# Two generator steps instead of one for each state step of the sample's HGRN branch

**Profile.** One profiled execution on the slowest core, in us unless ns is written; L12 is line 12 of the kernel. 1 busy time (PEld: TensorE's weight loads), 2 busy tenths in 40 slices (PEclk: granted clock), 3 DMA queues, 4 the chain that ended last, 5 costly groups with the idle time before them and its releaser, 6 DMA issues.

```text
span 1799.3 us, 33538 instructions; the slowest of 8 cores (1776.9 to 1799.3 us)
## 1 busy us (share of the span) xinstructions
PE 1469.7 (82%) x13424; PEld 734.7 (41%) x13424; DVE 843.8 (47%) x1517; ACT 742.4 (41%) x1354; POOL 47.5 (3%) x92
## 2 busy tenths in 40 slices
PE   3677576788979788998887899978876999988994
PEld 2322366643434344434333445333333454344442
DVE  2456752434265734443568444434674343443232
ACT  3635545124356323354665334346473333314021
POOL 1000000000000000010000000010000000100000
PEclk9767655568979899999999999989998999898997
DMA  9955701145983557544322132244212121352231
GB/s 204 194 177 135 197 28 20 25 123 135 208 207 117 123 122 179 153 176 132 115 94 94 48 115 76 95 160 156 103 38 72 71 95 49 129 213 94 94 141 53
DMA packets 60837, 214.15 MB, mean 119 GB/s; under 512 B 20624, under 2 KB 29200, under 8 KB 44176
## 3 DMA queue, kind: packets, MB, share of 16 engines
q1 hardware_dynamic: 44384, 126.19, 20.6%
q0 software_dynamic: 12272, 58.56, 16.0%
q10 hardware_dynamic: 4032, 27.26, 4.5%
HBM read 198.13 MB, written 48.44 MB: 137 GB/s over the span
## 4 chain that ended last, share of the span: by engine, by line
PE 63%; DVE 14%; ACT 12%; issue 7%; DMA 3%; DVEq 0%; SPq 0%; ACTq 0%; POOL 0%; POOLq 0%
PE ps L1255 14%; PE ps L1239 11%; PE ps L766 5%; PE ps L1163 4%; PE ps L880 3%; PE ps L1217 3%; PE ps L1206 2%; PE ps L977 1%; PE ps L1108 1%; PE ps L1054 1%; PE ps L953 1%; PE ps L858 1%; PE ps L849 1%; PE ps L1043 1%; PE ps L965 1%
## 5 line engine op out<-in xcount | busy, mean ns | idle before, releaser
L1239 PE MATMUL ps<-sb_hT,sb_yring 128*128 128x512 bf16 x1024 | 257.8, 398 | 2.9 <-DVE sb_arx L1790 1.8
L1255 PE MATMUL ps<-sb_yring,sb_ary 128*128 128x512 bf16 x1024 | 247.3, 391 | 4.7 <-DVE sb_arx L1790 4.6
L1924 DVE TENSOR_TENSOR sb_ary<-sb_ary 128x512 bf16<-128x512 f32 x128 | 87.9, 688 | 161.1 <-ACT sb_ary L1586 161.1
L1586 ACT ACTIVATE sb_ary<-ps 128x512 f32<-128x512 f32 x128 | 76.0, 596 | 196.9 <-PE ps L1239 196.5
L1255 PEld LDWEIGHTS ps<-sb_yring,sb_ary 128*128 128x128 bf16 x1024 | 95.7, 100 | 121.3 <-issue 23.9
L1239 PEld LDWEIGHTS ps<-sb_hT,sb_yring 128*128 128x128 bf16 x1024 | 94.5, 101 | 118.7 <-issue 31.4
L1163 PE MATMUL ps<-sb_hT,sb_yring 128*128 128x512 bf16 x512 | 128.6, 401 | 7.8 <-DMA sb_yring<-wbf 3.6
L1898 DVE SCALAR_TENSOR_TENSOR sb_ary<-sb_ary,ps 128x512 f32<-128x512 f32 x64 | 43.9, 686 | 157.9 <-PE ps L1206 146.8
L1935 DVE TENSOR_TENSOR sb_ary<-sb_ary,ps 128x512 f32<-128x512 f32 x64 | 43.9, 687 | 139.7 <-PE ps L1255 139.7
L1790 DVE TENSOR_TENSOR sb_arx<-ps,sb_arx 128x512 bf16<-128x512 f32 x80 | 55.0, 687 | 83.0 <-PE ps L977 82.6
L766 PE MATMUL ps<-sb_hT,sb_xring 128*128 128x512 bf16 x352 | 86.0, 390 | 8.1 <-DMA sh_p<-sb_arx 4.1
(11 more groups left out here) (414 smaller groups left out, 2466.9 us busy)
## 6 DMA issues: line engine op xcount, KB each, us to landing
sb_yring<-wbf SPq DMA_DIRECT2D x54, 1024.0 KB, 4.9
sb_xring<-wbfx ACTq DMA_DIRECT2D x24, 1024.0 KB, 5.8
sb_yring<-wy POOLq DMA_DIRECT2D x18, 1024.0 KB, 11.5
wbf<-sb_yring SPq DMA_DIRECT2D x18, 1024.0 KB, 5.9
sb_yring<-wbf SPq DMA_DIRECT2D x24, 768.0 KB, 6.0
sb_ary<-xp POOLq DMA_DIRECT2D x16, 512.0 KB, 5.8
y_p<-sb_ary POOLq DMA_DIRECT2D x16, 512.0 KB, 5.0
sb_yring<-wy POOLq DMA_DIRECT2D x8, 768.0 KB, 9.3
```

The costliest lines, as they stand in the source:

```text
L1239: m = e.matmul(p, wu[:, k, (fb % 4) * 128:(fb % 4 + 1) * 128], h[:, k, 0:n], start=k == 0, stop=k == 7)
L1255: m = e.matmul(p, M.aT[:, k, i * 128:i * 128 + r], wd[k // 8][:, k % 8, :], start=k == 0, stop=k == 15)
L1586: e.activation(M.rl[s % 2][:, 0:n], pst[next(bank)][:, 0:n], AF.Relu)._wait_ge(*on("up_mm", b, s)).then_inc(*inc("rl", b, s))
L1924: e.tensor_tensor(M.aT[:, s % 16, 0:n], rl, rl, ALU.mult)._wait_ge(*on("rl", b, s)).then_inc(*inc("aT", b, s))
```

**Timings so far.**

- time, median of 3: 1802.52 us (1793.31 to 1803.02)
- profiled execution: 1800.87 us, span 1799.3 us on its slowest core (7)
- spans of the 8 cores: 1776.9 to 1799.3 us
- TensorE busy: 1469.7 us (82%)
- VectorE busy: 843.8 us (47%)
- ScalarE busy: 742.4 us (41%)
- chain that ended last: PE 63%, DVE 14%, ACT 12%, issue 7%, DMA 3%

**Computes.**

```python
def step(S, xs):
    qc, kc, vc, gc = xs
    b = jnp.cumsum(gc, axis=2)
    inter = jnp.einsum('bhtk,bhkv->bhtv', qc * jnp.exp(b), S)
    ...
    intra = jnp.einsum('bhts,bhsv->bhtv', att, vc)
    b_last = b[:, :, -1:, :]
    S_new = S * jnp.exp(b_last[:, :, 0, :, None]) + jnp.einsum(
        'bhsk,bhsv->bhkv', kc * jnp.exp(b_last - b), vc)
    return S_new, inter + intra
```

**Patch.** Each state step of the sample becomes two steps, on all three engines: a first one with the cast (ScalarE) and the masked v (VectorE), in which TensorE has nothing, and a second one with TensorE's products and VectorE's additions and scaling. The rate at which the sample's steps are laid beside block 0's goes from 0.25 to 0.4. By the step counts the four state steps were released behind main steps 17, 21, 25 and 29; now their first halves are released behind 14, 19, 24 and 29 and their second halves behind 17, 22, 27 and 32. No instruction is added or taken away.

```diff
 HGRN_PROJECTIONS = 17
-STATE_RATE, STATE_BEHIND = 0.25, 10
+STATE_RATE, STATE_BEHIND = 0.4, 10
 RWKV_RATE = 0.8
...
             if g.is_s:
                 for j in range(4):
+                    yield
                     e.wait_ge(*on("hst_act.s0b", j))
                     for k in range(16):
                         m = e.matmul(po[:, j, 4 * k:4 * k + 4], B.s0b[:, k, :], B.qtT[:, j, 4 * k:4 * k + 4], start=False, stop=j == 3 and k == 15)
...
                         e.wait_ge(*on("hst_pe.so", j - 1))
                     e.copy(B.s0b[:], B.s0f[j % 2][:])._wait_ge(*on(f"s0f{j % 2}", j)).then_inc(*inc("hst_act.s0b", j))
+                    yield
                     if j == 3:
                         e.wait_ge(*on("hst_pe.so", 3))
                         keep_o(0)
...
                         m = e.tensor_tensor(B.vbd[0:64, :, vh], vj.rearrange("p (o v) -> p o v", o=1).to_broadcast([64, 16, 64]), selv, ALU.mult)
                     m.then_inc(*inc("hst_dve.vbd", j))
+                    yield
                     s0 = B.s0f[j % 2]
                     e.wait_ge(*on("hst_act.s0b", j))
                     for q in range(4):
```

**Outcome.** The edit hardly moved the run time (-0.38%).

The changed kernel takes 1792.35 us (median of 20 runs), the kernel before 1798.72 us beside it (20 runs; it had 1802.52 in the first three). The ratio is 0.9962, with a 95% interval of 0.995 to 0.9974: 6.8 us less, within 5 and 9. One run of the kernel before (1888 us) and two of the changed kernel (1880 and 1894 us), in which the cores of one die show a lower clock, count in the medians but are left out of the ratio and of all that follows. The mean of the eight cores' spans, averaged over the runs, is 1782.1 us for the changed kernel. For the kernel before it is 1786.8 us over the 21 runs that were taken beside the experiments, 4.7 us more. These were other groups of runs, and between them the kernel before itself varied (1788.1 in the one group, 1785.0 in the other), so the 4.7 us are rough.

What follows compares the result with a forecast made beforehand. TensorE was taken as the limit from 116 to 158 us; 8.9 us at the second and third step, 1.3 at the first, 0 to 2 at the fourth, less about 1, gave 9 to 11 us: 1792 us, range 1783 to 1802.

Steps and rivals of the forecast that it cites:

- The waits for the cast end: Block's projections, TensorE at the state products: its waits for ScalarE's cast, 5.33, 3.54 and 6.27 us, were to go.
- should both hide: Block's projections: cast (1.90 us) and mask product (1.26 us), one step ahead, fit beside two projections of 1.89 us each.
- 8.9 us at the second and third step, less 1: Block's projections: cast waits of 5.33 and 3.54 us gained; about 1 us back from delayed block mixes.
- 1.3 us at the first step: First state step: TensorE's 1.34 us wait for VectorE's mask product, counted as gained.
- 0 to 2 us gained at the fourth step: Fourth step, among the keys: VectorE is the limit after 160 us, so the 6.27 us wait mostly doesn't count.
- The sample's branch ends about where it did: Sample's branch: the rate of 0.4 makes up for the doubled steps, so its end hardly moves.
- the rest moves up as a whole: Rest of the program: order unchanged, should move up as a whole, with a little lost to later waits.
- The rival that was named: Third and fourth casts: state read-back lands after the earlier cast, ScalarE waits several us; 1808 us; slower had chance 0.07.

**Why the prediction was right, and where its sum was not.**

**The time.** 1792 us was forecast, with a range of 1783 to 1802, and 1792.35 was measured. That the two agree so closely is luck. The sum had a gain of 9 to 11 us, taken from 1802.52 us, the median of three runs; the kernel before then took 1798.72 us in 20 runs, and the gain was 6.8 us in the slowest core and about 4.7 in the mean of the cores. The largest chance, 0.57, had gone to faster by over 0.5%; the kernel became faster by 0.38% (interval 0.26 to 0.5%), the outcome that had been given 0.36. Several steps of the sum were wrong by more than the total shows.

**The main cause of the measured outcome.** TensorE, which is the limit in the block's projections, no longer waits for ScalarE's cast of the sample's state: 5.33, 3.54 and 6.27 us before the change, nothing after it. The stretch of the projections, with two of the steps, fell from 43.1 to 37.7 us, alike on all eight cores, the stage before it by about 1.5 us like for like. At the same rate but with undivided steps, the stretch of the projections took 43.5 us. Of the gain in these two stages, 1.7 us were given back in the keys, the stage behind the projections, and 3.0 us in the stage behind the keys, which ends with the sample's last key product. The division needs the higher rate to pay: with the division alone, at the old rate, the kernel took 1798.25 us, 0.9999 of before. But the rate does not need the division: with the rate alone, and 11.6 us of waits for the cast still there, it took 1791.89 us, 0.9962 of before, the same as the changed kernel. It gets there by taking the sample's state work out of the keys, which fell from 40.4 to 32.2 us, and by ending the sample's branch early, for an undivided state step more in the stage ahead of the projections (17.7 to 23.9 us; up to 2.8 us of it TensorE's lower clock among six fp32 products).

**The waits for the cast end: right.** The products with the state wait for nothing in the changed trace. That cast and mask product "should both hide" behind the block's projections was right for one cast and with nothing to spare: made twice, the cast lengthened the projections' stretch by 5.9 us in the changed kernel and by 4.1 in the old one.

**8.9 us at the second and third step, less 1: mis-sized.** It was 5.4 us. The prediction took the wait that ended last as the whole wait. Of the 5.33 us at the second step the cast itself was 1.88; ahead of it ScalarE made a mix, loaded a table (1.28 us) and made two activations, and these are still there. VectorE's mix now waits for them, VectorE's additions to the state stand behind that mix, and TensorE, now early, waits 2.67 us for the additions. At the third step there is no table load; there the additions stand behind the mix of the projection that TensorE has only just made, and TensorE waits 2.27 us. At both places it had waited about 0.5 us before. The Trainium skill says of queue order in "Perfetto Trace Analysis", section "Sequencer Loop", that the sequencer reads the instructions one after the other into the engine's queue, where each waits for its semaphores; the trace agrees: at the second step the additions start at 125.98 us, when the mix ahead of them is done, although their product had been there since about 124.1.

**1.3 us at the first step: right.** Cores with the same clock gained about 1.5 us there. The other 1.4 us of the mean come with TensorE's clock: the block's fp32 products took 4.6 to 4.9 us on four cores of the one trace, where on one of them the granted clock is seen to fall to 1.2 GHz amid them, and about 3.1 us on every core of the other; in a further run of the old order one core of eight was slow.

**0 to 2 us gained at the fourth step: wrong side.** The keys grew from 40.4 to 42.1 us. VectorE is the limit there, as the prediction said; but it counted only VectorE's own work, which is the same, and not that TensorE's next projection stands behind the divided step. TensorE waited 8.26 us for the additions, and VectorE then 1.52 us for the mix of a projection made too late. With the fourth step alone put back in one piece the keys took 41.3 us; 0.9 us of the loss are not explained by this.

**"The sample's branch ends about where it did", and the rest moves up as a whole: the step that failed.** While the block moved up by about 7 us, the fourth head's state was ready 5 us later than before (175.1 for 169.9 us on one core). SyncE's queue goes on from that point with four reads of the other branch's state and one small read; they began 5.2 us later and also took longer to issue (21.61 and 9.15 us for 11.85 and 0.54; why is open). So its stores of two weight pieces went out at 206.9 instead of 199.2 us, within a microsecond of ScalarE's request for the sample's next weight piece, which before had followed them by 13.6 us. That read took 12.2 us instead of 5.3, and TensorE waited 2.42 to 5.47 us for it on five cores (before, about 1 us on two). With the two stores put behind the other branch's states on the same queue, and nothing else changed, the wait was gone on seven cores of eight (0.71 us on the last) and the stage 2.5 us shorter (48.7 for 51.2). The Trainium skill says in "DMA: Bandwidth & Descriptors", section "Queues, rings and completion order", that the queues share the same DMA engines, each of which turns between the queues that have work for it, packet by packet; the lengthened read agrees with that, though no run here looked at single packets.

**The rival that was named** (a cast that waits for the state to be read back, and 1808 us) did not come about in the changed kernel: no cast waits for it in the trace. The cost of lateness came further on in the same queue, where a transfer that is not waited for itself got in the way of one that is.

**What to carry to other kernels.**

When a wait is taken away, ask what the same engine would have waited for a moment later; here 5.33 and 3.54 us of waits for ScalarE went, and 2.67 and 2.27 us of waits for VectorE came in their place. When steps of a side branch are moved, follow the DMA queue that is released by its end: two stores that nobody waits for, 5.3 us later on average, cost 2.5 of 7 us. And try the schedule's one-number knob alone before the structural change: here it gave the same time.

**What the runs showed of the hardware.**

On one core, a 1 MB read that took 5.3 us to land took 12.2 us when two stores of 768 KB had been issued on another queue a microsecond earlier, and 4.9 us with the stores moved away. In one execution the same fp32 products took 4.6 to 4.9 us on four cores and 3.1 to 3.4 on the other four, with the granted clock at 1.2 GHz amid them on the slow core whose clock was read; the stage around them took 19.1 and 16.3 us on average. With the rate alone the same six products, now behind the first state step, took 5.9 us on all eight cores, with the granted clock at 0.50 from 110 to 113 us.
